# The sample stage in strips: caches loaded directly, spare-row copies earlier, state updates between output quarters

## The edit

Memory of the sample stage is laid out anew, with unused paddings. The sample's keys are spread by GpSimd and ScalarE over four strips of 32 partitions (two tokens in each), the values likewise, and the outer products contract over two rows of a strip. The read-out writes each pair of tokens to its own strip of 32 output partitions, and a small product with `odd` adds the strips. The cached keys are transposed for two groups at a time, and the score products alternate between upper and lower partitions. The caches are loaded from the inputs, and the copies of spare rows are issued between weight loads of the narrow stage. The output product of block 0 is cut in four parts with state updates between them, and the first layer norm is interleaved with the end of the sample's output.

```diff
+    odd = sb(both, "odd", [P, 16])
...
-    ska = sb(both, "ska", [HD, G, NS])
+    ska = sb(both, "ska", [P, G, NS])
...
+    pad0 = sb(both, "pad0", [P, 120])
...
+    padW3 = sb(s0, "padW3", [P, 72])
...
-    padW2 = sb(sW, "padW2", [P, 184])
+    padW2 = sb(sW, "padW2", [P, 256])
...
-    KT = sb(sS, "KT", [HD, G, NS, P])
+    KT = sb(sS, "KT", [P, 2, NS, P])
+    gs4 = sb(sS, "gs4", [P, G, 4, 32])
+    padS = sb(sS, "padS", [P, 568])
+    ro = sb(sS, "ro", [P, G * DV])
     Kw = sb(sS, "Kw", [P, NS, G, HD])
     Vw = sb(sS, "Vw", [P, NS, G, HD])
-    aqo = sb(sS, "aqo", [HD, G, 2, NS])
-    aq4 = sb(sS, "aq4", [HD, G, NS, HPG])
+    aqo = sb(sS, "aqo", [P, 2, 2, NS])
+    aq4 = sb(sS, "aq4", [P, 2, NS, HPG])
     km = [sb(sS, f"km{i}", [NS, NS, P]) for i in range(2)]
-    kt8 = sb(sS, "kt8", [NS, G, P])
-    qm = sb(sS, "qm", [P, G, NS, NS])
+    k2 = sb(sS, "k2", [P, 2, G, P])
+    gv = sb(sS, "gv", [P, G, DV])
+    qm = sb(sS, "qm", [P, G, NS, 32])
     knew = sb(sS, "knew", [NS, G, HD])
     gath = sb(sS, "gath", [NS, G, 3, DV])
...
+    padC = sb(sC, "padC", [P, 56])
...
+    def bank(i, j):
+
+        return 2 + j if i < 2 else 4 + j % 2
...
+        for s in range(2):
+            sp.wait_ge(h_out[s], stored(0, s, 5 - s))
+
+        def spare_rows(r):
+
+            for k in (2 * r - 22, 2 * r - 21):
+                sp.dma_start(obuf_dram[(NE + k) * P:(NE + k + 1) * P, :], h_dram[k % NB]).then_inc(s_out, 16)
+
         for r in range(11, 15):
             raw_load(r)
+            spare_rows(r)
         wide_load(0, 2)
         wide_load(0, 3)
         sp.dma_start(R["swa_k_sample"][0, :, 0:WIN - 1], A["cache_swa_k"][0, :, 1:WIN]).then_inc(s_shift, 16)
-        raw_load(15)
-        raw_load(16)
+        for r in (15, 16):
+            raw_load(r)
+            spare_rows(r)
         sp.dma_start(R["swa_v_sample"][0, :, 0:WIN - 1], A["cache_swa_v"][0, :, 1:WIN]).then_inc(s_shift, 16)
         for r in range(17, 21):
             raw_load(r)
+            if r < 20:
+                spare_rows(r)
...
         wout_load(3)
+        sp.wait_ge(b_gg, upto(G * NB - 2))
+        state_load(ORD[1])
         sp.wait_ge(b_gg, upto(G * NB - 1))
         stash_done(sp, G - 1)
+        for j in range(4):
+            sp.dma_start(gv[32 * j:32 * j + 2], stash_dram[2 * j:2 * j + 2, :, 0, :]).then_inc(c_rin, 16)
+        sp.dma_start(Kw[0:WIN - 1], A["cache_swa_k"][0, :, 1:WIN].rearrange("n j g d -> j n g d")).then_inc(s_win, 16)
+        sp.dma_start(Kw[WIN - 1:WIN], A["cache_swa_k"][0, :, 0:1].rearrange("n j g d -> j n g d")).then_inc(s_win, 16)
+        wout_load(2)
+        state_load(ORD[2])
+        sp.dma_start(aqo[0:HD], asq[HD:P].rearrange("d (q r) c n -> d r q c n", r=2)[:, 0]).then_inc(c_rin, 16)
+        sp.dma_start(aqo[HD:P], asq[0:HD].rearrange("d (q r) c n -> d r q c n", r=2)[:, 1]).then_inc(c_rin, 16)
         sp.dma_start(gath[:].rearrange("n g c e -> n (g c e)"),
                      stash_dram.rearrange("n g c e -> n (g c e)")).then_inc(c_rin, 16)
-        sp.dma_start(aqo[:].rearrange("d g c n -> d (g c n)"), asq[HD:P].rearrange("d g c n -> d (g c n)")).then_inc(c_rin, 16)
-
-        state_load(ORD[1])
-        state_load(ORD[2])
+        sp.dma_start(Vw[0:WIN - 1], A["cache_swa_v"][0, :, 1:WIN].rearrange("n j g d -> j n g d")).then_inc(s_vwin, 16)
         sp.wait_ge(s_kc, 2)
         sp.dma_start(R["swa_k_sample"][0, :, WIN - 1], knew[:]).then_inc(s_new, 16)
         sp.dma_start(R["swa_v_sample"][0, :, WIN - 1], sva[SR:PAD0]).then_inc(s_new, 16)
-        wout_load(2)
-        stageB_done(sp)
-        state_load(ORD[3])
-
-        def mg_load(k, s):
-
-            if not (isinstance(k, int) and k < 2):
-                sp.wait_ge(t_T, upto(NB + k - 2))
-            sp.dma_start(mg[s][:], mg_dram[ds((k + 1) % NB, 1)].rearrange("o p n -> p (o n)")).then_inc(h_in[s], 16)
-
-        sp.wait_ge(s_new, 32)
-        sp.wait_ge(s_shift, 32)
-        for n in range(NS):
-            sp.dma_start(Kw[:, n], R["swa_k_sample"][0, n]).then_inc(s_win, 16)
-        sp.dma_start(Vw[:], R["swa_v_sample"][0].rearrange("n j g d -> j n g d")).then_inc(s_win, 16)
-        for h in range(HPG):
+
+        def sample_bias(h):
             sp.dma_start(sbias[32 * h:32 * h + 32, :],
                          bass.AP(tensor=brow_dram.tensor, offset=brow_dram.offset + h * P * LROW + WIN,
                                  ap=[[HPG * P * LROW, G], [0, NS], [1, WIN]])).then_inc(b_gn, 16)
             sp.dma_start(ssink[32 * h:32 * h + 32, :],
                          bass.AP(tensor=A["sinks"].tensor, offset=A["sinks"].offset + h,
                                  ap=[[HPG, G], [0, NS], [1, 1]])).then_inc(b_gn, 16)
+
+        for h in range(HPG):
+            sample_bias(h)
+        sp.wait_ge(s_new, 32)
+        sp.dma_start(Vw[WIN - 1:WIN], R["swa_v_sample"][0, :, WIN - 1:WIN].rearrange("n j g d -> j n g d")).then_inc(s_vwin, 16)
...
+        stageB_done(sp)
+        state_load(ORD[3])
+
+        def mg_load(k, s):
+
+            if not (isinstance(k, int) and k < 2):
+                sp.wait_ge(t_T, upto(NB + k - 2))
+            sp.dma_start(mg[s][:], mg_dram[ds((k + 1) % NB, 1)].rearrange("o p n -> p (o n)")).then_inc(h_in[s], 16)
+
+        for k in range(2):
+            mg_load(k, k)
...
-        for k in range(2):
-            mg_load(k, k)
-        for a in range(2):
-            sp.dma_start(obuf_dram[(NE + a * NB) * P:(NE + (a + 1) * NB) * P, :],
-                         h_dram.rearrange("b p n -> (b p) n")).then_inc(s_out, 16)
...
+        mg_load(2, 0)
...
+                    pool.memset(gs4[:], 0.0).then_inc(s_qm, 1)
                     pool.memset(qm[:], 0.0).then_inc(s_qm, 1)
-                    pool.wait_ge(s_qm, 1)
+                    pool.wait_ge(s_qm, 2)
                     pool.wait_ge(b_eq, upto(n - 8))
                     pool.wait_ge(b_kk, upto(n - 8))
                     for k in range(G):
-                        pool.tensor_tensor(qm[:].rearrange("p g n m -> p g (n m)")[:, k, 0:NS * NS:NS + 1],
-                                           gsq[:, k], gse[:, k], ALU.mult)
+                        pool.tensor_copy(gs4[:, k, :, 0:2], gsk[:, k].rearrange("p (j i) -> p j i", i=2))
+                        pool.tensor_tensor(qm[:].rearrange("p g (j i) m -> p g j (i m)", i=2)[:, k, :, 0:34:33],
+                                           gsq[:, k].rearrange("p (j i) -> p j i", i=2),
+                                           gse[:, k].rearrange("p (j i) -> p j i", i=2), ALU.mult)
...
         act.wait_ge(s_pe, S_KT8)
-        act.copy(kt8[:].rearrange("n g k -> n (g k)"), PS[0:NS, 4]).then_inc(s_kc, 1)
         act.copy(knew[:].rearrange("n g d -> n (g d)"), PS[0:NS, 5, 0:G * HD]).then_inc(s_kc, 1)
+        act.wait_ge(s_kc, 1)
+        for i in range(2):
+            act.activation(k2[:, i].rearrange("p g k -> p (g k)"), PS[:, 4], ACT.Copy, scale=odd[:, i:i + 1]).then_inc(s_kc, 1)
         act.copy(qks[:].rearrange("n g m -> n (g m)"), PS[0:NS, 2, 0:G * NS]).then_inc(s_kc, 1)
-        stageB_done(act)
+        act.wait_ge(b_o, upto(G * NB - 1))
         out_high(2)
...
 
-        for a in range(8):
+        for a in range(4):
             act.wait_ge(s_pe, S_KT + a)
-            act.copy(KT[:].rearrange("p g n k -> p (g n k)")[:, a * 512:(a + 1) * 512], PS[0:HD, 6 + a % 2]).then_inc(act_s, 1)
+            act.copy(KT[:].rearrange("p q n k -> p (q n k)")[:, a * 512:(a + 1) * 512], PS[:, 6 + a % 2]).then_inc(act_s, 1)
+        act.wait_ge(act_s, 4)
+        for r in range(2):
+            last = act.copy(KT[r * HD:(r + 1) * HD, :, :, WIN - 1],
+                            ska[r * HD:(r + 1) * HD].rearrange("d (q r) n -> d r q n", r=2)[:, r])
+        last.then_inc(act_s, 1)
+        act.wait_ge(s_og, 1)
+        act.copy(ro[:], PS[:, 0:2].rearrange("p a n -> p (a n)")).then_inc(act_s, 1)
...
         act.wait_ge(s_dve, S_NMX)
...
+        dve.tensor_copy(odd[:, NS:2 * NS].rearrange("p (j r) -> p j r", r=2), ident[:].rearrange("p (j r) -> p j r", r=32)[:, :, 0:2])
+        dve.reduce_sum(odd[:, 0:2], ident[:].rearrange("p (j r) -> p r j", r=32)[:, 0:2], X).then_inc(s_kc, 1)
...
+        def states(i, half):
+            g = ORD[i]
+            dve.wait_ge(s_pe, S_OUTER[i] + half)
+            for n in range(4 * half, 4 * half + 4):
+                last = dve.scalar_tensor_tensor(st[:, g, n], st[:, g, n], gse[:, g, n:n + 1],
+                                                PS[:, bank(i, n // 2), (n % 2) * DV:(n % 2 + 1) * DV], ALU.mult, ALU.add)
+            mark(last, s_dve)
...
         dve.wait_ge(b_gg, upto(G * NB - 1))
         stash_done(dve, G - 1)
-
-
-        def mark(ins, s):
-
-            ins.then_inc(s, 1)
-
-        def key_masks(i):
-            if i >= 2:
-                dve.wait_ge(s_pe, S_OUTER + 2 * (i - 2) + 1)
-            mark(dve.tensor_tensor(km[i % 2][:], kt8[:, ORD[i]:ORD[i] + 1, :].to_broadcast([NS, NS, P]),
```

(310 more changed lines are left out.)

6 lines of the change are left out of this document (removed).

## The computation

```python
q_g, k_g, v_g, r_g, log_a, q_a, k_a, v_a, gate_a, gate_b = combined_projection(h, w_in, gk_up, gk_bias)
...
s_new = jnp.exp(b_last[:, :, 0, :])[..., None] * s + jnp.einsum('nhjd,nhje->nhde', kc * jnp.exp(b_last - b), vc)
...
def swa_sample(q, k, v, cache_k, cache_v, rel_bias, sinks):
    kk = jnp.concatenate([cache_k.astype(k.dtype), k], axis=1)
    vv = jnp.concatenate([cache_v.astype(v.dtype), v], axis=1)
    scores = jnp.einsum('nqkgd,nckd->nkgqc', qg, kk).astype(jnp.float32) * (HEAD_DIM ** -0.5)
    scores = scores + rel_bias_for(dist, rel_bias)
    p = sink_softmax(scores, mask, sinks)
    o = jnp.einsum('nkgqc,nckd->nqkgd', p.astype(v.dtype), vv).reshape(n, s, ATT_HEADS * HEAD_DIM)
    return o, kk[:, -wb:], vv[:, -wb:]
...
merged = jax.nn.sigmoid(gate_a) * y_g + jax.nn.sigmoid(gate_b) * o_a.astype(h.dtype)
h1 = layer_norm(ALPHA * h + merged @ w_out, ln1_g, ln1_b)
f = hier_moe(h1.reshape(n * t, d), w_rg, b_rg, w_re, b_re, w_gate, w_up, w_down).reshape(n, t, d)
h2 = layer_norm(ALPHA * h1 + f, ln2_g, ln2_b)
```

## Where the time went without the edit

| quantity | before |
|---|---|
| median of 3 runs | 1860.51 us (1855.47 to 1861.29) |
| profiled execution, its own time | 1862.28 us |
| span of the profile | 1860.6 us |
| granted TensorE clock, mean | 0.948 |
| TensorE busy | 1708.0 us (92%) |
| VectorE busy | 1223.4 us (66%) |
| ScalarE busy | 882.8 us (47%) |
| moved by DMA | 422.91 MB |

### Profiler output for the unedited kernel

The page is one execution under the profiler, slowest core; times in us unless marked ns, Lnnn a source line. Parts: engine busy times, 40 slices in busy tenths (PEclk is TensorE's granted clock), DMA queues, the critical chain, the costliest instruction groups (busy, mean ns, idle before and its releaser), DMA issues.

```text
span 1860.6 us, 28695 instructions
## 1 busy us (share of the span) xinstructions
PE 1708.0 (92%) x9030; PEld 1439.1 (77%) x9030; DVE 1223.4 (66%) x1694; ACT 882.8 (47%) x1449; POOL 270.5 (15%) x321
## 2 busy tenths in 40 slices
PE   4899999999999999999997997299999999999954
PEld 4789999788888888888856886278888888888832
DVE  6411210678878877877763334778989889888826
ACT  4322221444444444445321222167787787788632
POOL 3200000111311211221110111100100100010034
PEclk9899999899999999999976998599999999999977
DMA  6379522424523433343296225489999999999854
GB/s 212 114 245 284 183 74 76 154 97 148 167 86 118 164 129 114 121 156 128 77 299 224 99 93 202 168 319 416 417 409 417 413 408 416 415 408 416 322 215 165
DMA packets 183313, 422.91 MB, mean 227 GB/s; under 512 B 24976, under 2 KB 123168, under 8 KB 158424
## 3 DMA queue, kind: packets, MB, share of 16 engines
q1 hardware_dynamic: 139856, 358.63, 52.6%
q10 hardware_dynamic: 33408, 30.94, 4.7%
q0 software_dynamic: 9968, 32.35, 4.4%
HBM read 354.83 MB, written 78.55 MB: 233 GB/s over the span
## 4 chain that ended last, share of the span: by engine, by line
PE 82%; DVE 5%; issue 5%; SPq 3%; DMA 2%; POOL 1%; ACT 1%; POOLq 0%; DVEq 0%; ACTq 0%
PE PS L1968 19%; PE PS L1969 18%; PE PS L1970 18%; PE PS L2009 3%; PE PS L2011 3%; PE PS L2010 3%; PE PS L2274 2%; PE PS L2067 2%; SPq L640 2%; PE PS L2112 2%; PE PS L2111 1%; PE PS L2152 1%; PE PS L2142 1%; PE PS L2094 1%; PE PS L2101 1%
## 5 line engine op out<-in xcount | busy, mean ns | idle before, releaser
L1837 DVE TENSOR_TENSOR wm_lo<-raw,wm_hi 128x2048 fp32r<-128x2048 f32 x192 | 434.3, 2290 | 70.0 <-ACT wm_hi L1329 65.2
L1329 ACT CAST wm_hi<-raw 128x2048 fp32r<-128x2048 f32 x192 | 363.3, 1911 | 73.9 <-PE PS L1970 44.6
L1968 PE MATMUL PS<-w_hi,hT_hl 128*128 128x512 f32 (+1 forms) x584 | 231.1, 396 | 0.0
L1969 PE MATMUL PS<-w_lo,hT_hl 128*128 128x512 f32 (+1 forms) x584 | 225.1, 385 | 0.0
L1970 PE MATMUL PS<-w_hi,hT_hl 128*128 128x512 f32 (+1 forms) x584 | 224.8, 385 | 0.0
L1968 PE MATMUL PS<-wm_hi,xT_hi 128*128 128x512 f32 x512 | 203.6, 398 | 2.9 <-DVE xT_lo L1899 2.9
L1970 PE MATMUL PS<-wm_hi,xT_lo 128*128 128x512 f32 x512 | 200.6, 392 | 0.0
L1969 PE MATMUL PS<-wm_lo,xT_hi 128*128 128x512 f32 x512 | 200.3, 391 | 0.0
L2009 PE MATMUL PS<-xa_hi,wn 128*128 128x384 f32 (+1 forms) x480 | 157.3, 328 | 2.2 <-ACT ev L1089 2.0
L2011 PE MATMUL PS<-xa_hi,wn 128*128 128x384 f32 (+1 forms) x480 | 155.9, 325 | 0.0
L2010 PE MATMUL PS<-xa_lo,wn 128*128 128x384 f32 (+1 forms) x480 | 155.8, 325 | 0.0
(11 more groups left out here) (343 smaller groups left out, 3287.5 us busy)
## 6 DMA issues: line engine op xcount, KB each, us to landing
raw<-in_w_gate SPq DMA_DIRECT2D x64, 1024.0 KB, 6.8
raw<-in_w_up SPq DMA_DIRECT2D x64, 1024.0 KB, 7.4
raw<-in_w_down SPq DMA_DIRECT2D x64, 1024.0 KB, 8.4
hT_hl<-hl_dram SPq DMA_DIRECT2D x70, 512.0 KB, 4.3
braw<-in_w_in SPq DMA_DIRECT2D x16, 1024.0 KB, 5.7
obuf_dram<-yb ACTq DMA_DIRECT2D x32, 512.0 KB, 8.3
nd_dram<-ev ACTq DMA_DIRECT2D x72, 192.0 KB, 2.4
nd<-nd_dram SPq DMA_DIRECT2D x36, 384.0 KB, 3.4
```

The lines of the kernel that those rows point to most:

```text
L1329: act.copy(wm_hi[:, j], raw[:, j]).then_inc(m_hi[j // 4], 1)
L1837: dve.tensor_tensor(wm_lo[:, j], raw[:, j], BF(wm_hi[:, j]), ALU.subtract).then_inc(m_lo[j // 4], 1)
L1968: pe.matmul(out, x_hi, w_hi_, start=start, stop=False)
L1969: pe.matmul(out, x_hi, w_lo_, start=False, stop=False)
```

## Timing with the edit

The kernel now needs 2.9% more time.

| quantity | before | after |
|---|---|---|
| median | 1860.48 us (1855.47 to 1861.29) | 1914.13 us (1912.22 to 1916.94) |
| ratio to before | 1 | 1.0289, 95% interval 1.0271 to 1.0308 |
| span of the profile | 1860.6 us | 1913.7 us |
| TensorE busy | 1708.0 us | 1673.7 us |
| granted clock, mean | 0.948 | 0.930 |

The change makes the kernel 53.7 us slower, though TensorE has 34.3 us less to do. The stages ahead hardly move: the last attention product of the wide stage starts at 929.9 us before and at 928.2 us after. From there to the first expert's index cast it is 266.6 us before (1196.5 us) and 318.8 us after (1247.0 us), 52.2 us more. What follows takes 664.1 and 666.7 us. So the loss lies between about 930 and 1070 us.

A forecast was written before the change was run, and what follows sets the result against it. The prediction took the kernel as bound by TensorE. Savings of 8.4 + 8.4 + 10 + 5 + 3 + 4 = 38.8 us, less 10 us given back, left about 29: 1832 us, 1812 to 1851 us in 8 of 10 cases.

The forecast's parts named there:

- the sum's term for new waits: Sample stage: 10 us given back, as state updates, output-weight splits and softmax interleave with the product and TensorE waits on VectorE.
- the prediction's sum: Sample stage, about 937 to 1020 us: 38.8 us taken off TensorE's queue, 10 us given back, about 29 us left.
- a wait for the first merged block: Sample stage: TensorE's 8.4 us wait goes, as the load now comes ahead of most cache and bias loads.
- TensorE's idleness from 1010 to 1020 us: End of the sample's output: TensorE works only 1.6 us there; freeing the first output product earlier saves another 8.4 us.
- the release of the product by VectorE: End of the sample's output: VectorE frees the first output product earlier, saving 8.4 us.
- The read-out on column strips: Sample read-out, 18.4 us: strips along the columns, overlap not shown by any row before; 4 us off.
- The softmax: Sample stage: interleaved with the product, among the causes of new TensorE waits on VectorE covered by 10 us.
- Outer products: Sample stage, 20.1 us: now alternate between two strips and overlap; 10 us off.
- Scores: Sample scores, 10.1 us: now alternate between row halves and overlap; 5 us off.
- Key transposes: Transposes of the cache, 6.1 us: halved in number; 3 us off.
- The way to the other side: Narrow stage: spare-row copies delay weight loads 20 us or more, strips return at most 15; near 1868 us.

## Afterwards

### Why the prediction was wrong

It said 1832 us with a range of 1812 to 1851 us, and faster; measured were 1914.13 us, 53.7 us slower than before. The step that failed is the sum's term for new waits. It gave back 10 us, for waits on VectorE, and put the new loads at nothing: it never asked what shape they have. TensorE's two new waits were for loads, and came to 53.7 + 38.8 = 92.5 us.

**The main cause.** The change loads each cache in two DMAs, of 127 rows and of 1 row, because the sample's new row has to take the last place. A load of 127 rows ran at 23 GB/s, with a DMA share of 0.07 of 16 engines, which is about one engine's work by the estimate above; SyncE's load queue, which issues in program order, stood still behind the two for 42.2 and 46.3 us. Held up by the load of the keys, the sample's rows put aside in DRAM (the stashed rows) kept TensorE waiting for 53.7 us; held up by the load of the values, a state kept it for 38.8 us. With nothing but these two loads cut in 112 and 15 rows (the mended version in what follows) the kernel took 1834.43 us (ratio to before 0.9858, interval 0.9835 to 0.9882), 79.7 us less. The kernel before, with one load of the same size cut in 127 rows and 1 row, took 1901.93 us, 40.2 us more. With the two loads cut in 125 and 2 rows the changed kernel took 1846.07 us.

The measurements side by side: for 127 rows a DMA share of 0.07 and stalls of 42.15 to 46.29 us; for 125 and 2 rows a share of 0.34 to 0.36 and stalls of 5.65 to 10.81 us; for 112 and 15 rows 1.01 and 2.99 us in the queue, at a share of 1.07 to 1.12 with other loads beside them (930 to 940 us). Only these counts were run. Why 127 rows get so small a share was not shown.

**The size of the gain without that fault.** With the two loads mended the change brings 27.3 us (1834.43 against 1861.71), and the prediction's sum had 29. That is partly luck, since three of its terms were off:

- The prediction took off 8.4 us for a wait for the first merged block (128 rows of input to the output product), and another 8.4 us for TensorE's idleness from 1010 to 1020 us. They are one and the same wait, counted twice, and it is not the first block's. The chain of waits of the kernel before shows it: the sample's output is stored, then the third merged block is loaded, and only then TensorE goes on. From 995 to 1030 us, start, duration and piece:

```profile
1013.34 1.22 DVE km L1736
1014.58 1.78 DMA mg_dram<-km
1016.38 3.55 DMA mg<-mg_dram
1019.98 1.97 PE PS L1975 x8
```

  The change asks for this block ahead of the output states and the sample's result: at 961.91 us in the mended version, against 1016.38 us before. The gain is 8.4 us, once, and the release of the product by VectorE, to which the second 8.4 was put down, was not what TensorE waited for.
- The read-out on column strips was given 4 us, because no row showed such strips overlapping. They do: it went from 18.4 to 5.8 us, and the product that adds the strips costs 3.6, so 9.0 us remain.
- The 10 us put aside for new waits were nearly all one: TensorE waits 10.2 us in the mended version for the stashed rows, behind state and output-weight loads. From 930 to 940 us the DMA share was 1.07 to 1.12, so these loads and the cut cache loads had all 16 engines at work (the profile's share passes 1 here). The softmax, which the prediction suspected, cost TensorE one wait of 1.5 us; the split of a merged block cost another of 1.5 us, where it had cost 2.6 before. No wait for the split output weights stands among TensorE's waits.

The other terms held. Outer products: 10 forecast, 20.1 to 8.7 us in the mended version. Scores: 5 forecast, 10.1 to 5.2. Key transposes: 3 forecast, 6.1 to 3.6. In full for the mended version: 8.4 + 9.0 + 11.4 + 4.9 + 2.5 - 10.2 = 26.0 us, beside 29.9 us that the stretch from the end of the wide stage to the first expert got shorter (266.6 to 236.7); 3.9 us of it are not assigned. That halves of 64 rows overlap was rightly read from the attention scores of the wide stage (16 records of 285 ns in 1.2 us); that strips with two rows do so too was taken over from them, and came out (64 records of 500 ns each in 8.7 us; before, 64 of 483 ns in 20.1 us). The clock is not what made these products shorter: both kernels ran outer products at a granted clock of 0.50, where 16 records took 7.0 us before (from 962.5 us) and 16 took 2.1 us in the mended version (from 941.8 us).

The groups of the mended version from 905 to 1020 us. The same products took 20.1 us (outer), 18.4 (read-out), 10.1 (scores) and 6.1 (key transposes) in the kernel before:

```profile
L2221 PE MATMUL PS<-gv,k 2*128 2x256 f32 x64 | 8.7, 500 | 10.2 <-DMA gath<-stash_dram 10.2
...
L2210 PE MATMUL PS<-raw,qm 128*32 128x256 f32 x64 | 5.8, 508 | 0.0
...
L2269 PE MATMUL PS<-aq,KT 64*128 64x4 f32 x64 | 5.2, 296 | 0.1
...
L2258 PE MATMUL PS<-ident,Kw 128*128 128x128 f32 x16 | 3.6, 416 | 0.0
```

**The way to the other side** was named as the spare-row copies holding back the narrow stage's weights. That did not happen: the first attention scores start 3.8 us later (324.3 to 328.1 us), but the wide stage's last product starts 1.7 us earlier. With the copies put back in the sample stage the scores started no sooner (329.1 us, against 328.9 in the mended version), so the 3.8 us are not the copies'; what they are stays open. That kernel took 1844.43 us, 10.0 us more than the mended version, so moving them helps. The real way to the other side was in the same queue, at the loads of the caches.

The paddings and the new places in memory were not tried by themselves; what they are worth is inside the 27.3 us and stays open. The granted clock was 0.50 from 935 to 965 us, where TensorE did nothing, so it cost nothing in that stretch; what the lower mean clock (0.930, before 0.948) cost elsewhere was not separated from the waits.

### What to carry to other kernels

Before costing what a change takes off the compute engines, look at the row count of every new load: 127 rows cost 42 and 38 us here over 112 and 15 rows of the same bytes, and 125 and 2 rows cost 11.6 us over them for both loads together. When a small load shows tens of us in a queue's timeline, look at the one issued ahead of it, and at the DMA share at that time. When two numbers of equal size lie close in time (8.4 and 8.4 us), check by their start times that they are two.

### What the runs showed that was not expected

- A load queue can be held up by a single slow load while the DMA engines are nearly idle: 42.24 us with a DMA share of 0.07 to 0.10. The loads behind it use many engines (a share of 0.72 once they ran, from 970 to 980 us) and waited all the same. Behind 9.4 MB of row copies a small load stood for 30.91 us, but there the engines were busy (a share of 1.10 from 960 to 970 us).
- Four column strips of 32, each fed by its own 256 columns, overlap almost fully. In both kernels two heads were read out at a granted clock of 1.00: 32 records with 8 output partitions took 7.1 us before (from 931.3 us), 32 records on the four strips 1.9 us in the version with 112 and 15 rows (from 929.7 us), 3.6 times less. Over all four heads and both clocks it was 18.4 and 5.8 us.
